# A two-block transformer kernel: score matmuls on 64 rows with three products, and on 128 rows with four

## The edit

Three things change, all in the loop over the 8 heads.

**Operands.** `qa_hi` and `qa_lo` become one tile per pair, `q_parts[k]`: pair k's rounded queries lie on its own 64 partitions and what is left over on the other 64. `ka_hi` and `ka_lo` become two tiles per pair: `k_lead[k]` has pair k's rounded keys on both halves, `k_rest[k]` their left-over on both halves. One matmul of 128 rows with `q_parts[k]` and `k_lead[k]` then adds hi by hi and lo by hi; one with `k_rest[k]` adds hi by lo and lo by lo. ACT makes the rounded parts in 2 + 4 instructions of 64 partitions (before 1 + 1 of 128), DVE the left-overs in 2 + 4 (before 1 + 1).

**Scores.** `scores(t, k)` is four matmuls of 128 rows (2 products, 2 banks) for one pair, and the pairs no longer stand in turns.

**Order.** In round t PE now does S1 of t+1, V of t-1, S0 of t+2, T of t. The 16 transposed meta rows go to bank 7 instead of bank 4; the transpose that writes them waits for R of t-1. ACT's order is E0 of t, R of t-2, P of t-1, E1 of t, the square of t-3.

```
-        ka_hi = o.put("ka_hi", [P, TP], F32R)
-        ka_lo = o.put("ka_lo", [P, TP], F32R)
+        k_lead = [o.put(f"k_lead{k}", [P, TP], F32R) for k in range(2)]
+        k_rest = [o.put(f"k_rest{k}", [P, TP], F32R) for k in range(2)]
...
-        qa_hi = o.put("qa_hi", [P, TP], F32R)
-        qa_lo = o.put("qa_lo", [P, TP], F32R)
+        q_parts = [o.put(f"q_parts{k}", [P, TP], F32R) for k in range(2)]
...
-                    act.activation(qa_hi[:, :], qTa[:, :], ACT.Copy).then_inc(S["aa_qh"], 1)
-                    act.wait_ge(S["aa_ks"], 4 * h + 1)
-                    act.activation(ka_hi[:, :], kTa[:, :], ACT.Copy).then_inc(S["aa_kh"], 1)
+                    for k in range(2):
+                        half = slice(k * HD, (k + 1) * HD)
+                        act.activation(q_parts[k][half, :], qTa[half, :], ACT.Copy).then_inc(S["aa_qh"], 1)
+                    act.wait_ge(S["aa_ks"], 7 * h + 1)
+                    for k in range(2):
+                        for n in (k, 1 - k):
+                            act.activation(k_lead[k][n * HD:(n + 1) * HD, :], kTa[k * HD:(k + 1) * HD, :], ACT.Copy).then_inc(S["aa_kh"], 1)
...
                     for t in range(NT + 1):
                         exp(t, 0)
-                        if t >= 3:
-                            result(t - 3)
-                        if t >= 4:
-                            square(t - 4)
-                        exp(t, 1)
+                        if t >= 2:
+                            result(t - 2)
                         if t >= 1:
                             take_pt(t - 1)
-                    for t in range(NT - 2, NT):
-                        result(t)
-                        square(t - 1)
+                        exp(t, 1)
+                        if t >= 3:
+                            square(t - 3)
+                    result(NT - 1)
                     take_pt(NT)
...
-                        for n, (q, keys) in enumerate(((qa_hi, ka_hi), (qa_hi, ka_lo), (qa_lo, ka_hi))):
+                        for keys, part in ((0, k_lead), (1, k_rest)):
                             for b in range(2):
-                                for t, k in which:
-                                    m = P if t < NT else META
-                                    rows = slice(k * HD, (k + 1) * HD)
-                                    last = mm(bank(2 * k + b, BANK, 0, m), q[rows, t * P:t * P + m], keys[rows, b * BANK:(b + 1) * BANK], start=(n == 0), stop=(n == 2))
-                                    if n == 2 and b == 1:
-                                        last.then_inc(S["aa_s"], 1)
+                                last = mm(bank(2 * k + b, BANK, 0, m), q_parts[k][:, t * P:t * P + m], part[k][:, b * BANK:(b + 1) * BANK],
+                                          start=(keys == 0), stop=(keys == 1))
+                        last.then_inc(S["aa_s"], 1)
...
-                        else:
-                            pe.wait_ge(S["aa_pt"], 18 * h + 2 * t)
                         pe.wait_ge(S["aa_c"], 9 * h + t + 1)
...
-                        turn(bank(4, m, 0, META), e[0:m, T1:T2], m).then_inc(S["aa_t"], 1)
+                        if t >= 1:
+                            pe.wait_ge(S["aa_y"], 9 * h + t + CREDIT)
+                            if m < P:
+                                seen(pe)
+                        turn(bank(7, m, 256, META), e[0:m, T1:T2], m).then_inc(S["aa_t"], 1)
...
-                        if t >= 1:
-                            pe.wait_ge(S["aa_y"], 9 * h + t + CREDIT)
...
-                    scores((1, 0))
+                    scores(1, 0)
                     for t in range(NT + 1):
+                        if t < NT:
+                            scores(t + 1, 1)
+                        if t >= 1:
+                            values(t - 1)
                         if t + 2 <= NT:
-                            scores((t + 1, 1), (t + 2, 0))
-                        elif t < NT:
-                            scores((t + 1, 1))
+                            scores(t + 2, 0)
                         if t < NT:
                             turn_probs(t)
-                        if t >= 1:
-                            values(t - 1)
```

More of the change, by code:

```diff
@@ L1547, in _ @@
                 with dve.Fori(0, HEADS) as h:
-                    dve.wait_ge(S["aa_qh"], h + 1)
-                    dve.tensor_tensor(qa_lo[:, :], qTa[:, :], qa_hi[:, :], ALU.subtract).then_inc(S["aa_ql"], 1)
+                    for k in range(2):
+                        half, other = slice(k * HD, (k + 1) * HD), slice((1 - k) * HD, (2 - k) * HD)
+                        dve.wait_ge(S["aa_qh"], 2 * h + k + 1)
+                        dve.tensor_tensor(q_parts[k][other, :], qTa[half, :], q_parts[k][half, :], ALU.subtract).then_inc(S["aa_ql"], 1)
                     dve.wait_ge(S["w_used"], tile_done(A0 + 3 * h + 1))
                     dve.tensor_copy(thirds(kTa[:, :]), banks(3, 3, CH)).then_inc(S["aa_ks"], 1)
-                    dve.wait_ge(S["aa_ks"], 4 * h + 1)
+                    dve.wait_ge(S["aa_ks"], 7 * h + 1)
                     for k in range(2):
@@ L1555, in _ @@
                         dve.tensor_copy(kmeta[half, k * META:(k + 1) * META], kTa[half, T1:T2]).then_inc(S["aa_ks"], 1)
-                    dve.wait_ge(S["aa_kh"], h + 1)
-                    dve.tensor_tensor(ka_lo[:, :], kTa[:, :], ka_hi[:, :], ALU.subtract).then_inc(S["aa_ks"], 1)
+                    for k in range(2):
+                        for n in range(2):
+                            half = slice(k * HD, (k + 1) * HD)
+                            if n == 0:
+                                dve.wait_ge(S["aa_kh"], 4 * h + 2 * k + 1)
+                            dve.tensor_tensor(k_rest[k][n * HD:(n + 1) * HD, :], kTa[half, :], k_lead[k][half, :], ALU.subtract).then_inc(S["aa_ks"], 1)
                     dve.wait_ge(S["aa_bias"], h + 1)
```

38 lines of the change are left out of this document (20 added, 18 removed).

## The program it belongs to

```
def block(qb, pb):
    s = einsum('bqhmd,bkhmd->bhmqk', qb, k) * scale          # m = 0, 1; d = 64
    dist = abs(qp[:, None] - pos[None, :])                    # 0 where a meta token is involved
    s = s - slopes[None, :, None, None, None] * dist
    p = softmax(s, axis=-1)
    w = p[:, :, 0] - lam * p[:, :, 1]
    return einsum('bhqk,bkhe->bqhe', w, v)
```

## Baseline

| | |
|---|---|
| median of three executions | 3808.25 us |
| the profiled execution | 3809.24 us |
| its span | 3807.1 us |
| mean granted clock of PE | 0.96 of full speed |
| PE busy | 3518.0 us (92%) |
| PE's weight loads (PEld) busy | 3032.4 us (80%) |
| DVE busy | 1419.5 us (37%) |
| ACT busy | 991.5 us (26%) |
| POOL busy | 781.9 us (21%) |

### Its profile

How to read it: one execution, slowest core, us unless ns; L and a number is a source line. 1 busy time by engine, 2 the same in 40 slices (tenths; PEclk the granted TensorE clock), 3 DMA queues, 4 the chain that set the end, 5 groups by cost and what they waited for, 6 DMA issues and landing times.

```text
span 3807.1 us, 54098 instructions
## 1 busy us (share of the span) xinstructions
PE 3518.0 (92%) x20966; PEld 3032.4 (80%) x20966; DVE 1419.5 (37%) x2330; ACT 991.5 (26%) x1723; POOL 781.9 (21%) x515
## 2 busy tenths in 40 slices
PE   8999988999999989999999999899999999699996
PEld 6666766888887868888888899777777999489996
DVE  3454343000004545555555520645555133511212
ACT  3232241000001224444444410244144211311112
POOL 3112203232322332111111132100100122012121
PEclk9999989999999999999999999999999999799998
DMA  3001112111112120000000011100000121468786
GB/s 144 23 22 33 33 56 78 50 44 50 44 49 89 50 84 18 17 19 25 17 17 17 11 42 58 68 1 11 23 1 11 55 90 56 157 232 274 267 271 220
DMA packets 69590, 268.89 MB, mean 71 GB/s; under 512 B 9249, under 2 KB 9889, under 8 KB 68753
## 3 DMA queue, kind: packets, MB, share of 16 engines
q1 hardware_dynamic: 62304, 228.81, 17.3%
q0 software_dynamic: 5632, 17.05, 2.0%
q10 hardware_dynamic: 1584, 22.07, 1.4%
HBM read 229.55 MB, written 38.34 MB: 70 GB/s over the span
## 4 chain that ended last, share of the span: by engine, by line
PE 54%; DVE 4%; issue 2%; ACT 1%; DMA 0%; POOL 0%; ACTq 0%; DVEq 0%; POOLq 0%; SPq 0%
PE PS L511 23%; PE PS L499 6%; PE PS L2207 6%; PE PS L2096 4%; PE PS L2215 3%; PE PS L1950 3%; PE PS L1909 3%; PE PS L2075 3%; PE PS L2097 1%; PE PS L1951 1%; DVE EA L1586 1%; PE PS L2019 1%; PE PS L2062 1%; PE PS L2024 0%; PE PS L1922 0%
## 5 line engine op out<-in xcount | busy, mean ns | idle before, releaser
L511 PE MATMUL PS<-u_hi,w_hi 128*128 128x512 f32 (+1 forms) x2464 | 661.4, 363 | 39.9 <-DVE u_lo L465 11.5
L511 PE MATMUL PS<-u_lo,w_hi 128*128 128x512 f32 (+1 forms) x2464 | 653.5, 360 | 0.0
L511 PE MATMUL PS<-u_hi,w_lo 128*128 128x512 f32 (+1 forms) x2464 | 648.7, 358 | 0.0
L533 POOL CAST w_hi<-ring 128x1024 fp32r<-128x1024 f32 x174 | 183.0, 1052 | 1805.0 <-PE PS L511 1608.9
L511 PEld LDWEIGHTS PS<-u_hi,w_hi 128*128 128x128 f32 x2464 | 439.0, 190 | 114.5 <-issue 51.5
L511 PEld LDWEIGHTS PS<-u_hi,w_lo 128*128 128x128 f32 x2464 | 441.6, 189 | 57.1
L511 PEld LDWEIGHTS PS<-u_lo,w_hi 128*128 128x128 f32 x2464 | 443.0, 189 | 54.1
L535 POOL TENSOR_TENSOR w_lo<-ring,w_hi 128x1024 fp32r<-128x1024 f32 x174 | 419.6, 2411 | 14.0
L904 DVE TENSOR_TENSOR hid<-sq,PS 128x1024 f32 x22 | 26.9, 1221 | 457.9 <-PE PS L511 457.9
L1349 ACT ACTIVATE EA<-EA,small_sb 128x1040 f32<-128x1040 f32 x144 | 166.4, 1155 | 90.2 <-DVE small_sb L1586 90.1
L1586 DVE CUSTOM_DVE_ANT_0 EA<-PS,biasH,low_a 128x1024 f32<-128x1024 f32 x128 | 163.4, 1281 | 25.8 <-PE PS L1909 25.1
(11 more groups left out here) (332 smaller groups left out, 5274.3 us busy)
## 6 DMA issues: line engine op xcount, KB each, us to landing
ring<-in_stream SPq DMA_DIRECT2D x174, 512.0 KB, 3.5
w_gate_sb<-in_w_gate SPq DMA_DIRECT2D x64, 512.0 KB, 3.9
w_up_sb<-in_w_up SPq DMA_DIRECT2D x64, 512.0 KB, 7.1
w_down_sb<-in_w_down SPq DMA_DIRECT2D x64, 512.0 KB
x_keep<-xT ACTq DMA_DIRECT2D x2, 4176.0 KB, 13.0
xT<-x_keep ACTq DMA_DIRECT2D x1, 4176.0 KB, 12.9
x2T<-x_keep ACTq DMA_DIRECT2D x1, 4176.0 KB, 14.0
x_keep<-x2T SPq DMA_DIRECT2D x1, 4176.0 KB, 13.8
```

What stands on the lines that cost most here:

```text
L511: last = mm(bank(to_bank, width), w[j][:, c, :], src[:, c, b * width:(b + 1) * width], start=(c == 0 and k == 0), stop=(c == KD - 1 and k ...
L533: pool.tensor_copy(w_hi[j][:, :, :], w_raw[j][:, :, :]).then_inc(S["w_rounded"], 1)
```

## Expected

PE was taken to bound the kernel. Per head, +0.42, +0.36, +5.55 and -1.76 gave +4.57 us, 36.6 for eight, added to the profiled 3809.24: 3845.8, forecast as 3845 us, range 3828 to 3870.

## Measured

The kernel now needs 1.6% more time.

| | before | after |
|---|---|---|
| median of the timed runs | 3805.31 us (3800.82 to 3809.24, 4 runs) | 3868.73 us (3859.02 to 3873.65, 4 runs) |
| ratio | | 1.0164 [1.0147, 1.018] |
| span of the profiled execution | 3807.1 | 3850.8 |

The change makes the kernel slower by 1.6%, 63 us. The forecast was 3845 us with a range of 3828 to 3870: the direction is right and the time is in the range, but the size was put at 37 us. The profiled execution, which is not one of the four in the table, lost 43.7 us, the timed ones some 20 more.

The account below looks back on a forecast made before the run.

Parts of the forecast that it names:

- a round: Eight heads' loop, from one tile's transposes to the next's: 5.88 us, against 4.91 before.
- up to T of tile 0: Tile 0's scores inside the V projection, before its transposes: 2.00 us against 1.58, +0.42 a head.
- T of tile 0 to T of tile 1: First round of a head, between the transposes of tiles 0 and 1: +0.36 us a head.
- six rounds: From transposes of tile 1 to those of tile 7: 35.02 us against 29.47, +5.55 a head.
- T of tile 7 to T of tile 8: End of a head, from tile 7's transposes to the Q projection: 4.84 us against 6.60, -1.76.
- period of a head: Sum of the steps over one whole head: +4.57 us, 36.6 us for eight heads.
- The matmuls: Scores on PE: half-height matmuls already run side by side, so 8 full ones replacing 12 half ones add 0.49 us a round.
- Rival B's third way: Scores: 64-row matmuls do not overlap, so 12 to 8 saves 4 x 0.23 us a round; within B's 0.06.
- The wait for P: Value product waits for ACT's copies: 2.47 us after the transposes start, 1.99 of it PE work, so 0.48 waited.
- Rival A: PE's work alone decides the rounds, at 5.40 us: -0.60 a head, 3804 us, no change; chance 0.07.
- The operands: Extra ACT copies and DVE differences for keys hide beneath the V projection, with 4.7 us to spare before the first scores.
- rival C: Each round's new wait lowers PE's clock more, one or two times a head: +14 to +27 us, 3859 to 3872; chance 0.15.

Follow-up runs that it names:

- e2: The change's operands and 128-row score matmuls in the old order of PE and ACT work; 3832.58 us, 1.0054 of the kernel before.
- e3: The kernel before with the six score matmuls of one pair ahead of the six of the other; 3854.97 us, 1.0106.
- e5: The kernel before with the change's order of work but the old operands and 64-row score matmuls; 3947.03 us, 1.032.
- e8: The change with tile 7's value product inside the Q projection and tile 0's work brought forward; 3821.86 us, 1.0015 of the kernel before.
- e9: The kernel before with the next head's meta and first scores ahead of value products 6 and 7 in the grouped-query stage; 3783.71 us, 0.9921.
- e4: The change with tile 7's value product moved inside the Q projection, behind its first step; 3842.6 us, 1.0087 of the kernel before.
- e6: The kernel before with tile 7's value product moved inside the Q projection, behind its first step; 3817.08 us, 1.0015.
- e1: The change run again with no edit; 3870.07 us, 1.0152 of the kernel before.
- e12: The change run a third time with no edit; 3864.66 us, 1.0151 of the kernel before.
- e10: The change with the next head's meta and first scores moved ahead of value products in the grouped-query stage; 3834.81 us, 1.0075 of the kernel before.
- e7: The kernel before with tile 7's value product inside the Q projection and tile 0's work brought forward; 3826.43 us, 1.0036.

## Afterwards

### Why the prediction was right in direction and short in size

By its own steps, against the first profile of the change:

| step | forecast | measured |
|---|---|---|
| T to V | 2.47 | 2.40 |
| a round | 5.88 | 5.83 (the fifth, with S0 of the 16-row tile, 5.74; the sixth, without S0, 5.53) |
| first scores wait for k_rest | no, 4.7 us to spare | no, 4.6 us |
| up to T of tile 0 | +0.42 | +0.06 |
| T of tile 0 to T of tile 1 | +0.36 | +1.27 |
| six rounds | +5.55 | +4.97 |
| T of tile 7 to T of tile 8 | -1.76 | -0.94 |
| period of a head | +4.57 | +5.33 |

**The matmuls: right.** Two halves side by side are one full height (e2, e3, e5), so fewer matmuls took more time. Rival B's third way, that they do not overlap, is out.

**The wait for P: right.** It stands in each round, released by ACT's copy, at 0.22 to 0.35 us of shown idle time, 0.47 by the starts, for 0.48 forecast. Rival A, with PE's own work deciding, fell with it: 5.83 and not 5.40.

**The operands: right.** The timeline of the changed kernel shows the differences on DVE, four at 1.27 us, and the first scores 4.6 us behind the last:

```profile
1538.41 5.06 DVE L1564 TENSOR_TENSOR k_rest<-kTa,k_lead 64x1044 fp32r<-64x1044 f32 x4 [0.74 <-ACT k_lead L1322]
...
1548.06 0.73 PE L1914 MATMUL PS<-k_lead,q_parts 128*128 128x512 f32 x2
```

**The six rounds** came 0.58 us below the forecast, which is 4.6 us over the eight heads: 34.60 us for 35.02, as T is 0.90 us and not 0.96 and the last two rounds are a little shorter, and 29.63 before as the mean of eight heads for the 29.47 of the third. In the sixth T waits 0.66 us for C, so there the path over C decides, as forecast (5.53 for 5.62).

**The step that was mis-sized: the clock.** The sum took the third head as the pattern for all, and the rest of the program as fixed; the clock was left to rival C, at 14 to 27 us and 0.15. The measured 3868.73 us lie outside the 3834 to 3858 that the forecast gave itself and inside the 3859 to 3872 of rival C. But what C describes, a new wait in every round that makes the clock fall more, did not come: the rounds are 5.83 us, and in e8 the same waits stand at a granted clock of 1.00. That the stated range of 3828 to 3870 held, by 1.3 us, is in part luck. The clock acts in two places.

*Within the heads.* At the start, the forecast set a full-clock 5.88 us against the 5.52 us of the third head before, in which T of tile 0 ran at the lower level (2.10 us). In the profile of e9 the same head of the same code met the full clock, and there it is 4.60 us from T to T, with T at 1.17:

```profile
1648.63 1.17 PE L499 MATMUL PS<-eye_sb,EA 128*128 128x128 f32 x9 [0.77 <-DVE EA L1610]
1653.23 1.20 PE L499 MATMUL PS<-eye_sb,EA 128*128 128x128 f32 x9
```

The third head of the change, at the full clock too, takes 5.86. At one clock this step costs 1.27 us and not 0.36; the mean of the eight heads is the same +1.27, as both kernels meet the lower level at the start of heads (before in all eight, 4.80 to 6.68 us, in the change in four, 6.87 to 7.98). At the end, the forecast holds in four heads of eight (-1.75). In the other four the lower level is met. The end of two heads, timeline of PE, the first at 2.4 and the second at 1.2 GHz:

```profile
1603.10 1.20 PE L498 MATMUL PS<-eye_sb,EA 128*128 128x128 f32 x9 [0.66 <-DVE EA L1617]
1605.57 2.05 PE L1956 MATMUL PS<-Va,PTa 128*128 128x128 f32 x16 [1.26 <-ACT PTa L1339]
...
1607.96 0.75 PE L510 MATMUL PS<-u_hi,w_hi 128*128 128x348 f32 x3
...
1700.27 1.20 PE L498 MATMUL PS<-eye_sb,EA 128*128 128x128 f32 x9 [0.66 <-DVE EA L1617]
1702.73 3.60 PE L1956 MATMUL PS<-Va,PTa 128*128 128x128 f32 x16 [1.26 <-ACT PTa L1339]
...
1706.67 0.74 PE L510 MATMUL PS<-u_hi,w_hi 128*128 128x348 f32 x3
```

The waits of 0.66 and 1.26 us are the same in both. After them V takes 2.39 us to the next line in the one and 3.94 in the other, so T to Q is 4.86 (forecast 4.84) or 6.40. Over eight heads the measured steps are 0.8 us a head above the forecast at the end and 0.9 at the start: 13.8 us that the sum does not have. Against it stand 4.6 us of the rounds and 2.9 of the first step (+0.06 for +0.42), and what is left, 6.3, is within rounding the 6.0 us by which 42.6 us (8 x 5.33) lie above 36.6.

The lower level did not last longer than before: the clock records of both traces have 44 us of it in the heads' stretch. What changed is where it falls. Against the full-clock values above (4.60 and 4.92 before, 5.86 and 13.65 in the change) it costs some 7.7 us before, in the first rounds, and 12.8 in the change, half of it at the heads' ends. This is an estimate from the first profiles. By the same figures the change would cost 4.7 us a head, 37.7 in all, at the full clock, close to the 36.6 of the forecast; but that closeness is luck, since the first round was put 0.9 us too low, and the step before it and the six rounds together 0.8 too high. e4 shows that the place of the waits matters: without the one at the end, the heads' stretch is 16.3 us shorter, with an edit that saves 1.20 us a head at the full clock.

*Outside the heads.* The timed runs lost 63 us where the first profile lost 43.7. In the grouped-query stage the same code has two lengths, near 606 and near 622 us (e6). I take the slower 21 of the 59 executions of the kernel before for those that go the long way, though no profile shows one of them; of the change, 10 of 13 were at 3864 to 3874 us and a mean clock of 0.954 to 0.957, three near 3859 at 0.959. At one mean clock, 0.956, the kernel before takes about 3826 us and the change about 3868: 42 us, which is what the heads cost. So the change costs 42 to 44 us where it is made, and the rest may be that it more often meets the longer form of a later stage. For that second half the chain is not closed. Group against group it does not come out cleanly: the slower executions of the two kernels lie 44 us apart (3869 and 3826 us on average), the faster ones 55 (3859 and 3805). In e1 and e12, which are of the faster ones, 4 to 5 us more than before lie outside both stretches, and no run shows why. That the change's long executions are long in the grouped-query stage is inferred from e5 to e8, which show it there, and from e10, where filling that stage gave the timed runs at least 14 us more than the profile. No profile caught such an execution of the change, in three tries. Why an earlier stage decides it is open; e6 and e8 were long with fewer waits in the heads, so it is not simply more idle time there.

### What to carry to other kernels

Before half-height matmuls are replaced by fewer full-height ones, look at their spacing in the timeline: if four pass in the time of two, the halves already run side by side, and only the rows count. A consumer moved close behind its producer on another engine needs as much other work between them as the bare chain takes (here 2.4 us); of the 1.6% that the edits cost, most was made up once other work stood in two holes of each head (e8), though the old form with one of them filled stayed ahead in the heads (e6), and the best place for such filling was in a stage that nobody had changed (e9). A step taken from one head as the pattern should be read at the clock at which the forecast prices it: here the head before was at the lower level, and the difference came out 0.9 us too small. And a gain or loss of some 15 us in one stage of a long kernel is not settled by that stage: the timed runs have to say it, with the granted clock of each later stage beside them.

### What the runs showed of the hardware that was not expected

- **A later matmul overtakes.** In e3 matmuls on one half of the rows began while earlier ones on the other half were still to come, and twelve took 2.15 us instead of the 2.97 of single file. The Trainium skill, "TensorE: Matmul & The Clock Gate", "Step-by-step: what each phase is for", says that matmuls stay in program order. The rows differ from that between row halves: the second pair's ka_hi starts at 1676.91, ahead of a ka_lo of the first pair at 1677.14. The measurement decides.
- **One code, two lengths.** The grouped-query stage took 606.1 or 622.2 us with the same instructions and waits, at clocks of 0.97 and 0.94.
- **DVE beside GpSimd.** C of the tiles of 128 rows takes 1.30 us when alone, and 1.83 to 3.22 in every case where it overlaps GpSimd's subtraction of the weights: 1.83 to 1.85 before (the 1.85 of the earlier trace rows), 2.10 in the change, 3.15 to 3.22 in e7. Moving DVE's work earlier moved it under that subtraction.
- **T has several prices.** 1.04 us behind 64-row scores, 1.13 in e5, where such scores stand on both sides, 0.98 in e2 and 0.90 in the change. With the order as before, leaving the 64-row form took off 0.06 us a round (e2), for the 0.08 of the prediction, and 0.14 with the new order.
